# A decoder layer on eight cores: the near half's last two squares added by VectorE, its total and spread placed earlier among the down products, and four small operations moved ahead of waits

**Trace summary.** The page is one execution under the profiler, slowest core; times in us unless marked ns, Lnnn a source line. Parts: engine busy times, 40 slices in busy tenths (PEclk is TensorE's granted clock), DMA queues, the critical chain, the costliest instruction groups (busy, mean ns, idle before and its releaser), DMA issues.

```text
span 944.3 us, 10688 instructions; the slowest of 8 cores (938.8 to 944.3 us)
## 1 busy us (share of the span) xinstructions
PE 898.9 (95%) x3946; PEld 718.2 (76%) x3946; DVE 695.8 (74%) x969; ACT 377.6 (40%) x613; POOL 157.2 (17%) x111
## 2 busy tenths in 40 slices
PE   6589999999999999999999999999998999989995
PEld 2368888888888888888888887888887874658884
DVE  3798867858677586786767877678568877379976
ACT  5334116142341432414234142241445445378874
POOL 0000741121311212112121121212216200000000
PEclk9699999999999999999999999999999999999999
DMA  8784111352340422503325034241123529239992
GB/s 255 231 281 144 35 67 51 84 179 71 107 157 23 162 85 96 172 22 117 129 90 176 25 111 134 90 142 37 45 91 111 179 99 306 87 126 314 338 323 101
DMA packets 35943, 127.31 MB, mean 135 GB/s; under 512 B 4098, under 2 KB 5298, under 8 KB 35380
## 3 DMA queue, kind: packets, MB, share of 16 engines
q1 hardware_dynamic: 35748, 126.11, 40.9%
q0 software_dynamic: 144, 0.52, 0.1%
HBM read 126.09 MB, written 2.11 MB: 136 GB/s over the span
## 4 chain that ended last, share of the span: by engine, by line
PE 79%; DVE 11%; DMA 4%; issue 2%; ACT 2%; SPq 1%; POOL 0%; DVEq 0%; POOLq 0%; ACTq 0%
PE ps L780 21%; PE ps L781 21%; PE ps L782 21%; PE ps L1223 6%; PE ps L1240 3%; DMA w_raw<-wstream_in 2%; DVE mod_raw L1790 1%; PE ps L1160 1%; DVE op_lo L1843 1%; DMA x<-xT_in 1%; PE ps L970 1%; PE ps L1088 1%; DVE tt L1880 1%; DVE w_lo L2230 1%; DVE h_lo L1887 1%
## 5 line engine op out<-in xcount | busy, mean ns | idle before, releaser
L1958 DVE SCALAR_TENSOR_TENSOR x<-ps,gate_v,x 128x512 f32<-128x512 f32 x176 | 129.2, 747 | 44.5 <-PE ps L782 44.0
L1340 ACT ACTIVATE op_hi<-s_sums 128x512 fp32r<-128x512 f32 x72 | 44.5, 628 | 206.0 <-PE ps L782 84.9
L780 PE MATMUL ps<-u_lo,op_hi 128*128 128x512 f32 x288 | 112.4, 390 | 0.5 <-DVE u_lo L2016 0.5
L780 PE MATMUL ps<-h_lo,op_hi 128*128 128x512 f32 x288 | 112.2, 390 | 0.2 <-DVE op_lo L1843 0.2
L781 PE MATMUL ps<-u_hi,op_lo 128*128 128x512 f32 x288 | 112.1, 389 | 0.0
L782 PE MATMUL ps<-u_hi,op_hi 128*128 128x512 f32 x288 | 112.1, 389 | 0.0
L782 PE MATMUL ps<-h_hi,op_hi 128*128 128x512 f32 x288 | 112.1, 389 | 0.0
L781 PE MATMUL ps<-h_hi,op_lo 128*128 128x512 f32 x288 | 112.0, 389 | 0.0
L1843 DVE TENSOR_TENSOR op_lo<-s_sums,op_hi 128x512 fp32r<-128x512 f32 x72 | 59.6, 838 | 47.5 <-ACT op_hi L1340 47.3
L1843 DVE TENSOR_TENSOR op_lo<-w_raw,op_hi 128x512 fp32r<-128x512 f32 x90 | 72.8, 809 | 19.0 <-ACT op_hi L1340 17.9
L780 PE MATMUL ps<-t_lo,op_hi 128*128 128x512 f32 x216 | 84.0, 389 | 0.0
(11 more groups left out here) (257 smaller groups left out, 1799.2 us busy)
## 6 DMA issues: line engine op xcount, KB each, us to landing
w_raw<-wstream_in SPq DMA_DIRECT2D x91, 512.0 KB, 5.3
raw_h<-wstream_in SPq DMA_DIRECT2D x51, 512.0 KB, 14.0
late_raw<-w_modT_in SPq DMA_DIRECT2D x48, 512.0 KB, 3.4
mod_raw<-w_modT_in SPq DMA_DIRECT2D x24, 512.0 KB, 7.7
x<-xT_in SPq DMA_DIRECT2D x8, 512.0 KB, 9.5
wo_hi<-wo_in SPq DMA_DIRECT2D x1, 3072.0 KB, 13.4
line_dram<-line_row SPq DMA_DIRECT2D x1, 1536.0 KB, 13.5
w_uq<-uq_in SPq DMA_DIRECT2D x1, 1024.0 KB, 7.3
```

The source lines that it names most:

```text
L780: pe.matmul(psum, wh, al, start=start, stop=False, **group)
L1340: act.activation(op_hi[:, m % RING, :], op_source(i, m), ACT.Copy).then_inc(hi_split, 1)
L1958: dve.scalar_tensor_tensor(out=x[:, d, half(h)], in0=ps[:, down_bank(i, n), :], scalar=gate_v[:, 0, d:d + 1], in1=x[:, d, half(h)], op0=AL ...
```

**Timings so far.**

| | us |
|---|---|
| time, median of 3 runs | 946.56 (945.86 to 947.49) |
| the profiled execution | 946.1 |
| its span, slowest core (all: 938.8 to 944.3) | 944.3 |
| TensorE busy | 898.9 (95%) |
| VectorE busy | 695.8 (74%) |
| ScalarE busy | 377.6 (40%) |
| GpSimd busy | 157.2 (17%) |
| chain that ended last: TensorE | 79% of the span |
| the same: VectorE | 11% |

**Reference program.**

```python
x = x + 0.5 * g1 * swiglu(modulate(rms_norm(x, norm_ffn1), sh1, sc1), gate1, up1, down1)
h = modulate(rms_norm(x, norm_mix), sh2, sc2)
q_a, k_a, v_a, q_lat, kv_lat, k_rope = split(h @ w_in)
out_a = sliding_window_gqa(q_a, k_a, v_a, sinks, rel_bias)   # 8 heads, window 128, T5 bias, sinks
out_b = mla_attention(q_lat, kv_lat, k_rope, ...)            # 4 heads, low-rank q and kv, rope
x = x + g2 * (concat(out_a, out_b) @ w_o)
x = x + 0.5 * g3 * swiglu(modulate(rms_norm(x, norm_ffn2), sh3, sc3), gate2, up2, down2)
return rms_norm(x, norm_final)

def rms_norm(x, g):
    return x * rsqrt(mean(x * x, axis=-1) + 1e-6) * g
```

**Patch.** In the last step's near half GpSimd adds squares up to chunk 5, and VectorE adds the squares of chunks 6 and 7 between its results 9 and 10. TensorE's total moves from behind result 14 to behind result 11, and its spread from behind result 16 to behind result 13; VectorE's inverse deviation moves to behind result 12, and three results instead of two are added during the norm. ScalarE loads the table of the square root within the last step. Its copies of the residual go ahead of the emptying of the second latent tile. VectorE's addition to the bias goes to the head of `queries_and_keys`, and the second latent tile is made between the bias addition and the maxima of the first unit.

```diff
+POOL_SQUARES = KC - 2
 ...
             def sum_squares(h):
-                for c in range(1, KC):
+                for c in range(1, KC if h else POOL_SQUARES):
 ...
                     down(i, n, h, d)
-                    if last and n == KC + 5:
+                    if last and n == KC + 2:
                         total(0)
-                    if last and n == KC + 7:
+                    if last and n == KC + 4:
                         spread(2)
 ...
                 result_silu(i, 3)
+                if last:
+                    load_table(ACT.Sqrt, 2)
 ...
             def queries_and_keys():          # ScalarE
-                empty_latent(1)
                 for j in range(2):
                     act.wait_ge(x_turned, j + 1)
                     act.activation(x_tok[:, half(j)], ps[:, 5 + j, :], ACT.Copy).then_inc(x_tok_done, 1)
+                empty_latent(1)
 ...
-                for n in range(14 if last else 16):
+                for n in range(13 if last else 16):
                     added(i, n)
 ...
-                        if n == KC + 4:
+                        if n == KC:
+                            add_last_squares()
+                        if n == KC + 3:
                             invert(STD_AT[1])
 ...
+            def add_last_squares():
+
+                for c in range(POOL_SQUARES, KC):
+                    dve.wait_ge(sq_done, c + 1)
+                    dve.wait_ge(summed, c - 1)
+                    dve.tensor_tensor(acc[:, 0, :], acc[:, 0, :], sq[:, c % 2, :], ALU.add).then_inc(summed, 1)
 ...
                 def first_half(c):
-                    if 1 <= c <= 2:
-                        added(ITERS - 1, KC + 5 + c)
+                    if 1 <= c <= 3:
+                        added(ITERS - 1, KC + 4 + c)
 ...
             def queries_and_keys():          # VectorE
+                dve.wait_ge(bias_landed, 16)
+                step(dve.tensor_scalar(bias[:, :, 0:P], bias[:, :, 0:P], prev_mask, None, ALU.add))
                 dve.wait_ge(qk_turned, 1)
 ...
                 invert(LAT_STD_AT + 1)
-                dve.wait_ge(bias_landed, 16)
-                step(dve.tensor_scalar(bias[:, :, 0:P], bias[:, :, 0:P], prev_mask, None, ALU.add))
 ...
-            def maxima(u):
+            def maxima(u, between=None):
 ...
                 step(ins, biased)
+                if between is not None:
+                    between()
                 step(dve.tensor_reduce(mx[:, s, :].rearrange("p (g c) -> p g c", g=2), p4, AX.X, ALU.max))
 ...
             def attention():
-                maxima(0)
-                latent(1)
+                maxima(0, lambda: latent(1))
                 gate_diagonals(1, 0)
```

**Forecast.** TensorE was taken to set the time, stopping in three places for short chains on other engines. Gains of 1.3 + 1.28 + 1.7 = 4.3 us off 946.56 gave 942.3, taken as 942.5 us, range 940.3 to 945.0.

**Outcome.** Run time stayed within half a per cent, down by 0.31%.

| | us |
|---|---|
| time before, median of 9 runs | 946.79 |
| time after, median of 9 runs | 944.62 |
| ratio after to before, 95% interval | 0.9969 (0.9959 to 0.9979) |
| the profiled execution after | 943.74 |
| its spans by core | 935.9 to 941.9 |

The kernel became faster by 0.31%; the ratio stands for about 2.9 us (2.0 to 3.9 by its interval), the medians for 2.2. One of the nine executions before and two of the nine after took 961 us or more at a lower clock on part of the chip; the ratio leaves such executions out, here and in the experiments. The time lies in the forecast range of 940.3 to 945.0, near its upper end; 942.5 had been taken for the likeliest.

The account below looks back on a forecast made before the run.

Parts of the forecast that it names:

- The residual copies: Ahead of the latent queries: TensorE's 1.28 us stop ends, as the copies hide in ScalarE's idle 3.63 us; 1.28 us gained.
- The near half: End of the down products: earlier total and spread start projections near 725.2 instead of 726.1, slow products partly repaired; 1.3 us.
- the first term: Within the near half's 1.3 us: projections start sooner, near 725.2 instead of 726.1 us; 0.9 us.
- The way to a slower kernel that was named: Stop at 714.5 costs TensorE its clock; five results left take 6.8 us more, ending at 949; slower by over 0.2%: 0.04.
- The second term: Within the near half's 1.3 us: part of the slow products behind the wait ahead of the projections repaired; 0.4 us.
- The latent tile and the bias: TensorE's 2.10 us latent tile wait: bias in idle VectorE, another 1.5 us, partly paid back; score products may recover; 1.7 us.
- The end: Behind the attention gains TensorE is busy and hardly waits, so the whole gain should reach the kernel's end.

**Why the prediction was right, and where its sum was off.**

**The main cause.** One wait of TensorE is gone, and two others no longer cost it its clock. The wait for the residual copies ahead of the latent queries stood on every core before (1.3 us) and on none after. The wait ahead of the projections (2.8 us) had been followed by 1.2 GHz on seven of eight cores; it is now 0.2, and none falls there. The wait for the second latent tile (2.1 us) had been followed by 1.2 GHz on four of eight; it is now 0.9, and none falls there. The waits themselves mostly moved: new ones of 1.4 us at the near half's total and of 0.85 at the first probabilities took their place. On the mean of the cores the second feed-forward part starts 3.4 us sooner: measured from GpSimd's second addition of squares, the mark used throughout, 127.85 us instead of 131.22. With the near half's part put back as before, it starts after 129.31 us, so that part makes 1.5 us of it and the others 1.9. The measured ratio is 0.9969 (0.9959 to 0.9979), about 2.9 us.

**The residual copies, forecast 1.28 us: right.** ScalarE had been idle ahead of them, so they fit in. With the near half's part undone, the latent queries started 1.36 us sooner than before.

**The near half, forecast 1.3 us: the number was right, the way to it was not.** Of the 1.3 us, 0.9 were to come from projections that start sooner, and 0.4 from slow products repaired. Measured with and without this part in the otherwise changed kernel, the latent queries start 1.37 us sooner, but the projections start at the same time in the mean (19.23 us behind the mark instead of 19.26), and all of the gain lies behind their start: from there to the end of the work ahead of the latent queries it takes 43.2 us instead of 44.5, on every core. So the first term was much too large, the second about three times too small, and that the two errors cancelled is luck.

The first term failed at the new wait. The forecast said that the total would come about 1.4 us too early for its sum, and it waits 1.4 on all cores; it foresaw 0.6 us more ahead of the spread, which is 0.3 on five cores and none on the three whose slowed products let VectorE catch up. But on the five that keep their clock the projections start only 0.4 us sooner, and on the three whose clock falls 0.6 later. The way to a slower kernel that was named, clock lost at this wait, is real. It came on three of eight cores here and on 20 of 32 in the four other profiled kernels with this wait, for part of the products and not for all that were left, and cost 1.0 us on each of the three and 1.0 to 2.6 in the others, not 6.8. With total and spread one product later the wait and the fall both vanish, the first product of the core's own rows starts 1.2 us sooner in mean (19.51 instead of 20.69 us behind the mark), and the ratio to the kernel before is 0.9943 (0.9925 to 0.9962) instead of 0.9969.

The second term is the clock behind the old wait of 2.8 us. About 0.85 us of it can be read from core 2 before the change, where the clock held and the way was 43.9 us instead of some 44.7. The rest, half a microsecond, no run takes apart; core 2 waited another 0.4 us there for a normalised tile, once.

**The latent tile and the bias, forecast 1.7 us: mis-sized, it is 0.7.** From the first query product to the output weights the changed kernel takes 37.0 us on every core; before it was 36.9 on the four cores that kept their clock and 38.6 on the four that didn't. So nothing is won where the clock had held, and the 0.7 us in mean are the falls that no longer come: in all six profiled kernels with the residual copies and the bias addition moved ahead, the four score products ran at full clock on all eight cores, and in the two with both in their old places they were slow on four of eight. Which of the two moves does it, no run takes apart.

Two steps failed. First, the forecast read the slow score products (3.40 us for four) on the slowest core and took them for the rule. Second, it credited the earlier latent tile with up to 1.5 us and gave back only part of it. With the tile put back behind the maxima and the bias addition left early, the way takes 36.1 us instead of 37.0. The tile comes sooner, but it pushes VectorE's maxima back, and TensorE's turning of the first probabilities then waits 0.85 us for them. With the tile left where it was, the term would have come out at 1.6 us of the 1.7 forecast.

**The end, forecast to pass every gain on because TensorE hardly waits there: not borne out in the one pair of profiles, and open.** The second feed-forward part took 97.55 us before and 99.04 after, though nothing in it was changed. About 1.0 of the 1.5 us is TensorE's clock: in that profiled execution it fell behind TensorE's last wait for the low parts of the inner tile (1.8 us both before and after) on five of eight cores, and the last 24 products took 1.6 us more there; before it fell on none. With two idle products filling most of that wait it fell on none, and the tail was 6.1 us on all cores. Most of the other half microsecond is one core more. On core 1 the clock fell one wait earlier, behind one of 2.16 us, and its last low part starts 94.4 us into the part; the mean of the other seven cores is 91.6, against 91.4 of all eight before. In its stretch of 916 to 920 us the mean granted clock is 0.81 of 2.4 GHz (second row: the stretch, busy us of TensorE with its instructions, granted clock, DMA share, GB/s):

```profile
917.73 0.73 PE L1242 MATMUL ps<-w_hi,uT_lo 128*128 128x512 f32 x2 [2.16 <-DVE uT_lo L2296]
916.00:920.00 4.00, 2.27 (x7) 0.81 0.68 248
```

That the change brings this about isn't shown, and the other runs speak against it. The kernel before has but one profile, with no fall at the last wait; in the four other profiled kernels without idle products there it struck on two, four, five and four cores. The part took 98.5 to 99.5 us in all seven profiled kernels other than the one before, also in the one that starts it only 0.5 us sooner. And in 39 more executions of the kernel before, on the two chips of the experiments, the span has means over the eight cores of 942.5 to 945.6 us; the profiled one, with 941.3, lies below them all. On the chip with 30 of these their mean is 943.9 us. There the kernel without the near half's part has 941.1 (ten executions), and the one with total and spread a product later 938.9 (nine): 2.8 and 5.0 us less, where the traces give 1.9 and 4.5 at the start of the second feed-forward part. Nothing was handed back there. So 97.55 is likely a favourable draw; for the chip of the main comparison it stays open.

The Trainium skill, page "TensorE: Matmul & The Clock Gate", section "What's actually happening", states that the hardware's watch over TensorE's activity runs freely and isn't restarted by a kernel. By that rule one and the same wait may cost the clock on one core and not on the next. The traces agree: a wait of 1.4 us at the same place, on eight cores that run the same program, was followed by the lower clock on three cores with all parts of the change, on seven with the near half's part alone, and on six, three and four in the other three kernels with this wait.

**The sum.** Of the 4.3 us forecast, 1.0 too much for the latent tile leaves 3.3, and the traces show 3.4 at the start of the second feed-forward part. Between the two profiled executions 1.9 are left at the last product, between the medians of nine runs it is 2.2, and by the ratio 2.9 (2.0 to 3.9), so how much of the 3.4 reached the end isn't settled. The direction was safe, since each of the three stages came out sooner; that the near half's term fit was luck, and the range reached to 945.0.

**What to carry to other kernels.**

Place a reduction of TensorE where its input is finished, not one product ahead: a wait of 1.4 us between products costs its length and, on some cores, the clock behind it, while the same reduction one product later waited 0.03 us and let the next stage start 0.8 us sooner where the clock had held, 1.8 where it had fallen. When an operation is moved ahead on a busy engine, look at what it pushes back: TensorE got its tile sooner here and waited for the displaced chain instead. When a wait is taken away, look at what won: here the next stage started no sooner in the mean, and the gain was the clock that didn't fall behind the wait. And read clock losses on all cores before putting them into a sum; the slowest core before had slow score products, as three others did and four did not.

**What the runs showed of the hardware.**

- Waits much alike gave different clocks. Before the change the 2.8 us wait ahead of the projections was followed by 1.2 GHz in all or part of the next products on seven of eight cores, the 2.1 us wait at the scores on four; afterwards the 1.4 us wait at the total on three, and the waits of 0.9 and 0.85 us in the attention on none. In five profiled kernels with that wait of 1.4 us at the total it was followed by 1.2 GHz on 23 of 40 cores; a wait of the same length ahead of the first scores, in the kernel with the latent tile put back, on none of eight. A fall cost 1.0 us in the down products of the changed kernel (up to 2.6 elsewhere), 1.7 at the scores and 1.6 in the last down products.
- A float32 product of 384 columns is two matmul instructions; ten of these took 3.39 us and four 1.46, so an idle product of this kind costs 0.34 to 0.37 us per instruction and some 0.7 for the whole, where 0.32 had been reckoned.
